# First-block order of a two-layer decoder step on 8 cores: x loaded first, norms ahead of tables, state products moved across a block boundary

### Which function is being tuned?

```python
for layer in range(2):
    h = rmsnorm(x, norm_mix[layer])
    if layer % 2 == 0:
        z = h @ e_w_in                        # u | xq | xkv | kr
        u, xq, xkv, kr = z[..., :o1], z[..., o1:o2], z[..., o2:o3], z[..., o3:]
        y_s5, hr, hi = s5_mixer(u, h0_re, h0_im, lam_re, lam_im, log_dt, ...)
        q_nope, q_rope, ckv, k_rope = mla_project(xq, xkv, kr, pos, q_norm, w_uq, kv_norm)
        o = mla_attn(q_nope, q_rope, ckv, k_rope, w_uk, w_uv)     # prompt, and sample over a paged cache
        mix = concatenate([y_s5, o]) @ e_w_out
    else:
        mix = swa_attn(h @ o_w_in) @ o_w_out
    x = x + mix
    x = x + conv_ffn(rmsnorm(x, norm_ffn[layer]), ...)
y = rmsnorm(x, final_norm)

def rmsnorm(x, g):
    return x * lax.rsqrt(jnp.mean(x * x, axis=-1, keepdims=True) + EPS) * g

def s5_mixer(u, h0_re, h0_im, lam_re, lam_im, log_dt, b_re, b_im, ...):
    dt = jnp.exp(log_dt)[:, None]
    mag = jnp.exp(lr * dt)
    ar, ai = mag * jnp.cos(li * dt), mag * jnp.sin(li * dt)
    ...                                       # a diagonal complex scan over the tokens

def mla_project(xq, xkv, kr, pos, q_norm, w_uq, kv_norm):
    q = jnp.einsum('ntr,rhd->nthd', rmsnorm(xq, q_norm), w_uq)
    ...
    ckv = rmsnorm(xkv, kv_norm)
    k_rope = rope(kr, pos, MLA_THETA)
```

### What was edited?

The first block is gone: its memsets stand at the head of VectorE's program, and the load of x's first chunk, in two halves with a semaphore each, is the program's first load. The gains follow, and the loads of e_w_in are issued only when the second half of x has landed; the other constants go behind them. The squares of the first chunk run in two halves, and h is announced after every eighth of a chunk instead of once. On ScalarE the sines of the angles stand behind the drains of the second chunk (before: the first); on VectorE the norm of chunk 2 stands ahead of the row computation, and that of chunk 3 with the latents of chunk 1 ahead of the small complex arithmetic. The state products move to the end of TensorE's program in the projection block. In the third block w_uq and w_ukT are loaded right behind the row factors, without a wait, and VectorE interleaves its four rounds of products times rows with the reductions.

```diff
...
-        with nc.Block() as block:
-            @block.sync
-            def _(sp):
-                for dst, src in ((ident, "ident"), (gains, "gains"), (gq, "gq"), (hmask, "halo_mask")):
-                    sp.dma_start(dst[:, :], A[src]).then_inc(const_in, 16)
-                sp.wait_ge(const_in, 4 * 16)
-            @block.vector
-            def _(dve):
-                V.memset(ones[:, :], 1.0)
-                V.memset(eps[:, :], EPS)
-                V.memset(halfpi[:, :], float(np.pi / 2))
         def whole_turns(eng, ch, a, k):
...
+        fill_done = sem("constants_filled")
         sq_done, sum_done, root_done = sem("norm_squares"), sem("norm_sums"), sem("norm_roots")
...
                 act.wait_ge(sum_done, i)
-            nc.scalar.activation(dst, src, ACT.Square).then_inc(sq_done, 1)
+            halves = 2 if i == 0 else 1
+            c = dst.shape[1] // halves
+            for q in range(halves):
+                if i == 0:
+                    act.wait_ge(x_half_in[q], 16)
+                nc.scalar.activation(dst[:, q * c:(q + 1) * c], src[:, q * c:(q + 1) * c], ACT.Square).then_inc(sq_done, 1)
         def norm_sums(pe, i, sq, count, n):
-            pe.wait_ge(sq_done, i + 1)
+            pe.wait_ge(sq_done, i + 2 if i else 1)
             if i:
...
             for k in range(count):
+                if i == 0 and k == count // 2:
+                    pe.wait_ge(sq_done, 2)
                 m = MM(bank[:, SUMS, 0:n], ones[:, :], sq(k), start=k == 0, stop=k == count - 1)
...
         x_in, h_done = [sem(f"x_in{c}") for c in range(4)], sem("h_done")
+        x_half_in, gains_in, tiles_in_A, w0_done = [sem(f"x_half_in{q}") for q in range(2)], sem("gains_in"), 25, sem("s5_powers_done")
         tab_act, tab_dve, kr_in, kr_swapped, kr_done, lat_done = (sem(n) for n in ("s5_tab_act", "s5_tab_dve", "rot_k_in", "k_rope_swapped", "k_rope_done", "latents_done"))
...
         x_res_in = sem("x_residual_in")
+        s_part = sem("s5_products_part")
...
                             sp.wait_ge(tiles.full, t_in[c - 1])
-                        sp.dma_start(xc[:, c % 2, :, 0:n], A["x"][:, :, c0:c0 + n].rearrange("k p t -> p k t")).then_inc(x_in[c], 16)
-                        if c == 0:
+                        if c:
+                            sp.dma_start(xc[:, c % 2, :, 0:n], A["x"][:, :, c0:c0 + n].rearrange("k p t -> p k t")).then_inc(x_in[c], 16)
+                        else:
+                            for q in range(2):
+                                sp.dma_start(xc[:, 0, 4 * q:4 * q + 4, 0:n], A["x"][4 * q:4 * q + 4, :, 0:n].rearrange("k p t -> p k t")).then_inc(x_half_in[q], 16)
+                            sp.dma_start(gains[:, :], A["gains"]).then_inc(gains_in, 16)
+                            sp.wait_ge(x_half_in[1], 16)
                             for k in range(KD):
...
                             sp.dma_start(w[:, :, G5 * W5 + QL:], A["e_w_in"][:, :, G5 * W5 + QL:]).then_inc(w_kv_in, 16)
+                            for dst, src in ((ident, "ident"), (gq, "gq"), (hmask, "halo_mask")):
+                                sp.dma_start(dst[:, :], A[src]).then_inc(const_in, 16)
                             sp.dma_start(pages[:, :], A["pages"]).then_inc(page_in, 16)
...
+                    pe.wait_ge(fill_done, 1)
                     SUMS_AT = {(1, 3): 0, (2, 3): 1, (3, 1): 2, (3, 6): 3, (3, 9): 4}
...
                         n = chunks[c][1]
-                        pe.wait_ge(h_done, c + 1)
                         for q, (kind, m) in enumerate(W_CHUNK[c]):
...
                             for k in range(KD):
+                                if q == 0:
+                                    pe.wait_ge(h_done, KD * c + k + 1)
                                 if t == 0:
...
+                    pe.wait_ge(tiles.empty["A"], tiles_in_A)
+                    pe.wait_ge(root_done, 9)
+                    pe.wait_ge(w0_done, 1)
+                    for g in range(G5):
+                        r0 = slice((g % 2) * S5, (g % 2 + 1) * S5)
+                        for r in range(2):
+                            out = bank[r0, 4 * r + g // 8, (g // 2 % 4) * PB * W5:(g // 2 % 4 + 1) * PB * W5]
+                            mm = MM(out.rearrange("p (k h) -> p k h", k=PB), w0[:, r, g * S5:(g + 1) * S5],
+                                    utok[:, :, g * W5:(g + 1) * W5], start=True, stop=True)
+                        if g % 8 == 7:
+                            mm.then_inc(s_part, 1)
                 @block.scalar
...
                         if i in n_in:
-                            act.wait_ge(h_done, n_in.index(i) + 1)
+                            act.wait_ge(h_done, KD * (n_in.index(i) + 1))
                         elif i in n_lat:
...
                         n = chunks[c][1]
-                        act.wait_ge(x_in[c], 16)
+                        if c:
+                            act.wait_ge(x_in[c], 16)
+                        else:
+                            act.wait_ge(fill_done, 1)
                         inverse_used(n_in[c] - 2)
...
                                 latent_squares_root(3 if kind == "kr" else 4)
-                        if c == 0:
+                        if c == 1:
...
                             xs = xc[:, c % 2, k, 0:n]
-                            m = V.scalar_tensor_tensor(out=xs, in0=xs, scalar=gains[:, k:k + 1], in1=r, op0=ALU.mult, op1=ALU.mult)
-                        m.then_inc(h_done, 1)
+                            V.scalar_tensor_tensor(out=xs, in0=xs, scalar=gains[:, k:k + 1], in1=r, op0=ALU.mult, op1=ALU.mult).then_inc(h_done, 1)
...
+                    V.memset(eps[:, :], EPS)
+                    V.memset(halfpi[:, :], float(np.pi / 2))
+                    V.memset(ones[:, :], 1.0).then_inc(fill_done, 1)
+                    dve.wait_ge(gains_in, 16)
                     normed(0)
...
                     less_turns(ch, ang[:, :, :], angk[:, :, :], tab_dve)
+                    normed(2)
...
                     less_turns(ch, rows[:, 1, :], w0[:, 0, :], tab_dve)
-                    normed(2)
+                    dve.wait_ge(const_in, 48)
                     latents(0)
...
+                    normed(3)
+                    latents(1)
                     dve.wait_ge(tab_act, 2)
...
                         tt(out, v1, den, ALU.mult)
-                    normed(3)
-                    latents(1)
                     dve.wait_ge(tab_act, 3)
...
                     tt(w0[:, 1, :], w0[:, 1, :], rows[:, 0, :], ALU.mult)
+                    dve.sem_inc(w0_done, 1)
                     latents(2)
...
         wuv = nc.alloc_sbuf_tensor_at("sb_w_uv", [P, 2, H * DV], F32, offset=TOP + H * LQ * 4)
-        s_done, s_read, s_part, s_half, hh_done, y_done, y_out = (
-            sem("s5_" + n) for n in ("products", "products_read", "products_part", "half_read", "states", "outputs", "outputs_out"))
+        s_read, s_half, hh_done, y_done, y_out = (
+            sem("s5_" + n) for n in ("products_read", "half_read", "states", "outputs", "outputs_out"))
         re_full, re_read, im_full, im_read = (sem("s5_" + n) for n in ("re_full", "re_read", "im_full", "im_read"))
         fin_done, hs_done, ys_done, y_gelu = (sem("s5_" + n) for n in ("final", "sample_states", "sample_outputs", "gelu"))
+        s5_small = sem("s5_small_in")
         cleared, q_ready = sem("sample_cleared"), sem("queries_ready")
...
                 def _(sp):
-                    for dst, src in ((brow, "s5_b_rows"), (bw[:, :, :, :], "s5_b"), (cw[:, :, :, :], "s5_c"), (h0[:, :, :], "s5_h0"), (dskip[:, :], "s5_d")):
-                        sp.dma_start(dst, A[src]).then_inc(s5in, 16)
+                    sp.dma_start(brow, A["s5_b_rows"]).then_inc(s5in, 16)
+                    for gi in range(4):
+                        sp.dma_start(wuq_of(gi), A["w_uq"][gi]).then_inc(q_w_in[gi], 16)
                     sp.dma_start(rot_q, A["rot_q"]).then_inc(rot_q_in, 16)
+                    for a, b, part in ukT:
+                        sp.dma_start(part, A["w_ukT"][:, a:b, :]).then_inc(ql_in, 16)
                     sp.dma_start(wuk[:, :, :], A["w_uk"][:, :, 0:H * NOPE // 2]).then_inc(wuk_in, 16)
+                    for dst, src in ((bw[:, :, :, :], "s5_b"), (cw[:, :, :, :], "s5_c"), (h0[:, :, :], "s5_h0"), (dskip[:, :], "s5_d")):
+                        sp.dma_start(dst, A[src]).then_inc(s5_small, 16)
                     sp.dma_start(wuv[:, :, :], A["w_uv"]).then_inc(wuv_in, 16)
...
                     sp.dma_start(qaug[QK:QK + 1, :, :].rearrange("o h q -> o (h q)").rearrange("o (i q) -> o i q", q=P), ones[0:H * LQ // P, :]).then_inc(k_aug_in, 16)
-                    sp.wait_ge(s_done, 1)
-                    for gi in range(4):
-                        sp.dma_start(wuq_of(gi), A["w_uq"][gi]).then_inc(q_w_in[gi], 16)
-                    for a, b, part in ukT:
-                        sp.dma_start(part, A["w_ukT"][:, a:b, :]).then_inc(ql_in, 16)
...
                 def _(pe):
```

(40 more changed lines are left out.)

### Where does the old version spend its time?

How to read it: one execution, slowest core, us unless ns; L and a number is a source line. 1 busy time by engine, 2 the same in 40 slices (tenths; PEclk the granted TensorE clock), 3 DMA queues, 4 the chain that set the end, 5 groups by cost and what they waited for, 6 DMA issues and landing times. The chain is left out here.

```text
span 1095.6 us, 15019 instructions; the slowest of 8 cores (1057.7 to 1095.6 us)
## 1 busy us (share of the span) xinstructions
PE 971.8 (89%) x6103; PEld 826.3 (75%) x6103; DVE 510.9 (47%) x1006; ACT 319.3 (29%) x616; POOL 273.4 (25%) x188
## 2 busy tenths in 40 slices
PE   2879994999999999999579699999998867899996
PEld 1536883877767676677469699999997846899996
DVE  0299546438655777567352644433223542222201
ACT  1222330253313423223143445454330032211101
POOL 0092552034532101110045444444550000000000
PEclk9999997779999999999678788888888867888887
DMA  7511116212212102231055244543452601577674
GB/s 197 202 43 54 49 56 180 73 50 63 73 44 63 59 0 80 94 98 59 2 160 205 80 154 164 181 145 132 159 173 80 209 32 50 190 246 248 217 248 134
DMA packets 37997, 129.99 MB, mean 119 GB/s; under 512 B 7392, under 2 KB 17668, under 8 KB 30536
## 3 DMA queue, kind: packets, MB, share of 16 engines
q1 hardware_dynamic: 32040, 111.20, 31.7%
q0 software_dynamic: 5888, 17.83, 5.3%
HBM read 127.35 MB, written 1.09 MB: 117 GB/s over the span
## 5 line engine op out<-in xcount | busy, mean ns | idle before, releaser
L179 POOL TENSOR_TENSOR sb_trunk_weights_lo<-sb_stream_raw,sb_trunk_weights_hi 128x1024 fp32r<-128x1024 f32 (+2 forms) x46 | 113.6, 2470 | 134.8 <-ACT sb_trunk_weights_hi L172 134.8
L885 PE MATMUL ps_bank<-sb_queries,sb_s_powers 97*128 97x260 f32 (+5 forms) x512 | 138.2, 386 | 8.4 <-ACT sb_s_powers L1020 3.8
L885 PEld LDWEIGHTS ps_bank<-sb_queries,sb_s_powers 97*128 97x128 f32 (+1 forms) x512 | 89.5, 191 | 37.9 <-issue 14.3
L188 PE MATMUL ps_bank<-sb_trunk_h_hi,sb_trunk_weights_lo 128*128 128x262 f32 x352 | 109.2, 310 | 7.1 <-POOL sb_trunk_h_lo L1438 7.1
L189 PE MATMUL ps_bank<-sb_trunk_h_hi,sb_trunk_weights_hi 128*128 128x262 f32 x352 | 108.2, 307 | 0.0
L190 PE MATMUL ps_bank<-sb_trunk_h_lo,sb_trunk_weights_hi 128*128 128x262 f32 x352 | 108.1, 307 | 0.0
L179 DVE TENSOR_TENSOR sb_trunk_weights_lo<-sb_stream_raw,sb_trunk_weights_hi 128x1024 fp32r<-128x1024 f32 (+2 forms) x46 | 50.4, 1098 | 118.2 <-ACT sb_trunk_weights_hi L172 118.2
L172 ACT CAST sb_trunk_weights_hi<-sb_stream_raw 128x2048 fp32r<-128x2048 f32 (+2 forms) x46 | 75.5, 1644 | 102.4 <-PE ps_bank L190 92.5
L1478 PE MATMUL ps_bank<-sb_trunk_h,sb_stream_raw 128*128 128x132 f32 x704 | 95.6, 309 | 3.1 <-DVE sb_trunk_h L1567 3.1
L1478 PEld LDWEIGHTS ps_bank<-sb_trunk_h,sb_stream_raw 128*128 128x128 f32 x704 | 95.4, 222 | 3.3 <-issue 3.3
L334 POOL DMA_INDIRECT sb_stream_raw<-cache_T,sb_page_rows x64 | 67.7, 1057 | 111.9 <-PE ps_bank L814 61.3
(11 more groups left out here) (375 smaller groups left out, 1817.0 us busy)
## 6 DMA issues: line engine op xcount, KB each, us to landing
sb_stream_raw<-f_w_gu SPq DMA_DIRECT2D x44, 1024.0 KB, 5.9
sb_stream_raw<-f_w_down SPq DMA_DIRECT2D x32, 704.0 KB, 4.2
sb_stream_raw<-e_w_out SPq DMA_DIRECT2D x8, 768.0 KB, 5.1
sb_stream_raw<-o_w_in SPq DMA_DIRECT2D x6, 1024.0 KB, 5.9
sb_stream_raw<-o_w_out SPq DMA_DIRECT2D x4, 1024.0 KB, 5.9
sb_x_chunk<-x SPq DMA_DIRECT2D x3, 1024.0 KB, 11.5
sb_e_w_in<-e_w_in SPq DMA_DIRECT2D x2, 1536.0 KB, 14.3
sb_e_w_in<-e_w_in SPq DMA_DIRECT2D x8, 256.0 KB, 10.9
```

The costliest lines, as they stand in the source:

```text
L179: where.tensor_tensor(self.lo[:, n % self.RING, cols], self.stream.raw[:, n % SLOTS, cols], self.hi[:, n % self.RING, cols].bitcast(F32), ...
L188: self.nc.tensor.matmul(out, lo, x_hi, start=start, stop=False)
L885: mm = MM(out[:, c0:LT], kaug[0:rows, hh, kb * P:(kb + 1) * P], qaug[0:rows, h, c0:LT], start=True, stop=kb < 5)
```

### What were the times without the change?

| what | value |
|---|---|
| median of 3 runs | 1097.64 us (1093.61 to 1097.72) |
| the profiled execution | 1097.41 us, span 1095.6 us on its slowest core, core 2 (the others 1057.7 to 1091.4) |
| TensorE busy | 971.8 us, 89% of the span |
| VectorE, ScalarE, GpSimd busy | 510.9, 319.3, 273.4 us |
| TensorE busy in 0 to 24 us, 24 to 50, 75 to 100, 170 to 200 | 5.2, 20.4, 18.7, 15.9 us |
| TensorE busy in 200 to 500 us | 289.0 us |
| TensorE busy in 500 to 1096 us, granted clock there | 531.8 us, 0.80 of full speed |

### Faster or slower?

The edit saved 2.3% of the run time.

The changed kernel takes 1070.61 us (median of 4 runs, 1069.04 to 1071.22) against 1096.0 us (median of 4 runs, 1093.61 to 1097.72): 0.9768 of the time before, 95% interval 0.9744 to 0.9791, a gain of 25.4 us. The profiled execution took 1070.01 us, with a span of 1068.2 us on its slowest core, core 3.

The account below looks back on a forecast made before the run. Two stretches were taken to bound the kernel: TensorE fed chunk by chunk in the first block, and its waits at the block boundary. 10 + 8 - 1 + 10 = 27 us, less 1 for clock: 1097.6 - 26 = 1071.6 us, range 1062 to 1084.

Parts of the forecast that it names:

- first projection earlier: First block: with x loaded first and squares and h in pieces, the first projection begins near 16 us, 14 us earlier.
- of this kept at the second chunk: First block: weights go out later and x's second chunk lies behind them, so only 10 of 14 us stay.
- idle time ahead of the third chunk's sums: Projection block: TensorE's 8.11 us idle goes as the third chunk's squares come before the angle work; 8 us saved.
- given back at chunk 4's norm: Projection block: a norm now stands behind VectorE's row and table work (the prediction says chunk 3's); 1 us lost.
- block boundary: Before the queries: state products run inside the first block, w_uq leaves at once; about 8 of 18 us remain, 10 saved.
- time behind the queries: After the queries begin: work unchanged and slides earlier; 1 us allowed for a clock that falls a little in fuller stretches.
- The start: First block: x goes out at about 0.8 us, alone, its second half landing at 8 to 9; 10 us kept.
- The middle: Projection block: ScalarE waited 17.26 us for the tables' angles ahead of the third chunk's squares; reordering saves 8 us.
- The rival, less idling early and a lower clock later: Last 600 us: clock falls from 0.80 to 0.75, adding 35 us, kernel 1105 us; held unlikely, slower given 0.03.

### Why was the prediction right?

The prediction said 1071.6 us, a gain of 26 from 1097.6; measured are 1070.6, a gain of 25.4 from the 1096.0 that the kernel before took beside it. The cause of the gain is that TensorE's three gaps ahead of the query products shrink by 25.1 us on the mean of the cores (queries at 169.9 us instead of 195.0), and that the work behind the queries only slides forward (878.6 us instead of 879.7).

The sum, term by term, on the means over eight cores, in us of time saved:

| step of the prediction | forecast | measured |
|---|---|---|
| first projection earlier | 14 | 12.7 (30.9 to 18.2) |
| of this kept at the second chunk | 10 | 8.0 (61.0 to 53.0) |
| idle time ahead of the third chunk's sums | 8 | 9.0 (38.1 to 29.1 us from chunk 2 to 3) |
| given back at chunk 4's norm | -1 | -1.4 (70.6 to 72.0 us from chunk 3 to the last projection) |
| block boundary | 10 | 9.5 (25.3 to 15.8) |
| sum | 27 | 25.1 |
| time behind the queries (a lower granted clock was feared) | -1 | +1.1 (879.7 to 878.6), inside the spread of the traces |

**The start** was forecast with the right mechanism and 2 us too large. The first projection came 12.7 us forward: 4.6 us since x's first load is issued at 0.75 instead of 5.35 us, some 3.3 since its last squares begin 8.8 us after that issue instead of 12.0, and 4.9 since the way from those squares to the first projection is shorter (8.6 us instead of 13.5), with squares in halves and h by eighths. The prediction put the landing of x's second half at 8 to 9 us; its squares began at 9.5 us on the mean (8.90 on core 2, 10.57 on core 3). The second chunk of x lies behind 3.5 MB of weights (eight loads of 256 KB and one of 1536 KB), and ScalarE waits 18.43 us for it: that takes 4.7 of the 12.7 us back. With the weights sent off without waiting for x, the first chunk was 1.3 us later and the second 3.1 us earlier, so the hold gains 1.3 us at one chunk and loses more at the next. Done alone, the start moved the queries 8.4 us, close to the 8.0 in the table.

**The middle**, in which the third chunk's squares no longer wait for the tables' angles, was forecast at 8 by core 2's idle time alone; it gave 9.0. On the mean of the cores the idle time was 7.3 us (two cores had only 5), and the other 1.7 us are a term that the prediction left out: what the idle time did to the clock. The third chunk's sums took 5.5 us before and take 3.8 now, on the mean. On core 2 they came after 8.11 us of idle time, at a granted clock of 0.58 over 81 to 85 us, and took 5.21 us; now they run at 1.00 and take 3.62. A mean of 0.58 is mostly the lower of the two levels, 1.2 GHz, and 1.00 is the upper one, 2.4 GHz. The Trainium skill (TensorE: Matmul & The Clock Gate, section "What's actually happening") has an idle array at 1.2 GHz and a busy one at 2.4; this trace agrees. On core 2 chunk 3 followed chunk 2 in 28.4 us instead of 38.3, 9.9 less, of which the idle time is 8.1 and the clock 1.6. Why those sums had to wait is in VectorE's and GpSimd's lines of the kernel before, core 2:

```profile
54.60 0.17 DVE L554 TENSOR_SCALAR sb_s_vectors<-sb_s_par 128x16 f32<-128x16 f32 x1
...
55.26 7.13 POOL L400 TENSOR_TENSOR sb_s_turns<-sb_s_steps,sb_s_theta 128x4160 f32<-128x4160 f32 x1 [25.85 <-DVEq L558]
55.29 7.13 DVE L561 TENSOR_SCALAR sb_s_angle<-sb_s_theta 128x16 f32<-128x16 f32 x1
...
62.48 3.67 POOL L254 TENSOR_SCALAR sb_s_turns<-sb_s_turns 128x4160 f32<-128x4160 f32 x1
...
62.67 3.52 DVE L255 TENSOR_SCALAR sb_s_angle_k<-sb_s_angle_k 128x32 f32<-128x32 f32 x1
...
66.25 10.78 POOL L255 TENSOR_SCALAR sb_s_turns<-sb_s_turns 128x4160 f32<-128x4160 f32 x1
...
75.47 1.60 DVE L261 TENSOR_SCALAR sb_s_angle<-sb_s_angle 128x32 f32<-128x32 f32 x1
```

VectorE's operation on 16 elements takes as long as GpSimd's on 4160 that began 0.03 us ahead of it, where one of the same kind and size that began at 54.60 us took 0.17. The Trainium skill (SBUF — State Buffer, section "Who interferes with whom") says that a VectorE instruction in a mode that uses both port pairs contends with GpSimd for the pair that they share: whoever issues first has it for the whole instruction, and the other blocks fully. For this operation the trace agrees, 7.13 us against 7.13, though it does not show the mode. A later one on 32 elements takes 3.52 us and ends with GpSimd's second operation, the last one takes 1.60 and ends with its third, and the angles are done only at 77.07 us, 21.8 us after the first of GpSimd's three began. That GpSimd's work is the cause is read from these times; no run moved it away. The change leaves this chain as it is, and the gain came from no longer letting ScalarE wait for it ahead of the third chunk's squares. With that order put back in the changed kernel the 8.10 us gap returned and the kernel took 1088.3 us against 1077.5 on the same chip.

**The small loss at chunk 4**, VectorE's row and table work now ahead of its norm, was forecast at 1 and measured at 1.4 us. It is small mainly because h is announced by eighths: with the reordering alone and h announced as a whole, TensorE waited 2.7 to 4.8 us there, in the changed kernel between nothing and 2.1 us, and the reordering brought 4.2 us instead of the 7.4 that it brings on top of the other two parts. Against the changed kernel with only the order put back, on one chip, the third chunk's gap gave 10.4 us and chunk 4 took 3.4 back: their net of 7.0 is the 7 that the prediction had for the two, each of them is further from its forecast, and of the 3.4 us only 1.5 are the wait; the rest goes with a granted clock of 0.953 instead of 0.970 in that stretch, and is not explained further. The prediction treated the parts as independent, which they are not: done alone they moved the queries by 8.4, 4.2 and 8.8 us, 21.4 together, not 25.1. It came out since it counted the reordering's loss at the size that it has once h is announced by eighths.

**The boundary** between the projection block and the next was forecast at 10 and gave 9.5. The state products hide in the tail of the latents' norms: on core 2 they run from 149.90 to 155.99 us, and the next block starts at 157.39. They do not hide quite for free: on the means the tail from the last projection to the next block grew from 7.4 to 8.4 us, and from the block's start to the queries it fell from 17.9 to 7.4 (forecast 18 and 8). That last stretch is 6.7 us on core 2 and 8.2 on core 3: 2.7 and 4.2 us until the row factors have landed, and 4.0 for two rounds on VectorE. The prediction named both waits. With this part done alone the distance from the last projection to the queries fell from 25.3 to 15.4 us.

**The clock.** The rival, less idling early and a lower clock later, did not come true: on core 3, the slowest core after, the granted clock is 0.82 and 0.81 over 470 to 1068 us, and it was 0.81 and 0.80 over 500 to 1091 us before; on the mean of the cores it is 0.86 from 500 us on in both kernels. (With the prediction's own figures this rival comes to 1106 us, not the 1105 that it gave.) The 1 us that the prediction set aside for a lower clock was not needed. The four terms of the sum together were 2 us too large and this one 2 us too low, so that 26 us forecast stand beside 26.2 on the mean of the spans: the gaps and their sizes were forecast well within the range, the agreement within 1 us is luck.

### What carries over to other kernels?

Cut a change with several parts at markers that all its gaps share, such as the start of each chunk and of the next stage, and put each term of the sum at one of them; where the work behind the last marker keeps its length, the sum of the gaps is the time. Where an in-order engine waits for a slow side computation ahead of work that feeds the bottleneck, move the wait behind that work; then look for the engine that is next to be late, and let its consumer start on parts of the result. Idle time ahead of a stretch of matmuls can cost more than its length: here the sums behind 7.3 us of it ran at a lower clock and took 5.5 instead of 3.8 us.

### What did the runs show of the hardware that was not expected?

- A table load that waits behind a semaphore. Before, ScalarE's first table load ran at 5.35 us on core 2, while x was on its way; now it follows the wait for x's first half. On core 5 of the changed kernel the squares of both halves run back to back behind it, so there it lies on the path (on core 2 it ran from 5.89 to 7.17 us, with the first half already landed and its squares right behind it):

```profile
8.26 1.28 ACT L264 ACT_TABLE_LOAD   x1 [8.26 <-DMA sb_x_chunk<-x]
9.55 2.08 ACT L264 ACTIVATE sb_mix<-sb_x_chunk 128x1024 f32<-128x1024 f32 x2
```

The Trainium skill (ScalarE: Activation LUTs, section "What ACT_TABLE_LOAD costs") gives about 1283 ns for the load itself; the trace agrees with 1.28 us. A version with the load ahead of the wait was not tried.
- Loads issued behind a load slow it down on its way: x's second half, issued by 1.73 us in both kernels, was squared from 8.90 us where the weights waited for it and from 12.29 us where they were issued right behind it (core 2; on the means 9.5 and 12.6).
- The same work takes a different time by core and die: behind the start of the queries 866 to 906 us in one trace of the changed kernel, while the mean over the cores stays within 0.4% in all eight traces, 878.6 to 881.7 us.
